# Loading x already transposed, cast on the way, for the keys and values of a hybrid decoder layer

## The edit

The host hands over x a second time, as `x_kvT`: for each group of 512 rows, 128 feature rows by 8 chunks by 512 x rows, in f32. GpSimd issues one transfer of it per group, which converts f32 to bf16 on its way into `xTg`; `xTg` has three buffers instead of two. The cast `xb`, TensorE's transposes and VectorE's eviction into `xTg` are gone. The loads of `xt` remain, for ScalarE's sums of squares. `vtmp` now lies in the memory of `scr`, with the waits that this needs.

```diff
--- before.py
+++ after.py
@@ -93,6 +93,7 @@
         D[name] = nc.dram_tensor(name, list(shape), dt, kind="ExternalInput").ap()
 
     din("x_kv", [8192, 1024])
+    din("x_kvT", [16, 128, 8, 512])
     din("x_own", [16, 128, 1024])
     din("x_halo", [32, 1024])
     din("p_own", [16, 128, 256])
@@ -165,6 +166,7 @@
 
 
     NXT = 3
+    NXG = 3
     xt = [A("xt%d" % i, [128, 1024], F32) for i in range(NXT)]
     cosK = A("cosK", [128, 64, 32], F32)
     sinK = A("sinK", [128, 64, 32], F32)
@@ -184,9 +186,8 @@
     ni_t.append(ni_t[0])
     A.at = setup_from
     wst.append(A("wst_b", [128, 1504], F32))
-    xb = [A("xb%d" % i, [128, 1024], BF16) for i in range(2)]
     sqj = A("sqj", [128, 1024], BF16)
-    xTg = [A("xTg%d" % i, [128, 8, 512], BF16) for i in range(2)]
+    xTg = [A("xTg%d" % i, [128, 8, 512], BF16) for i in range(NXG)]
     ssqx = [A("ssqx%d" % i, [128, 4], F32) for i in range(2)]
     rstdx = [A("rstdx%d" % i, [128, 4], F32) for i in range(2)]
     csts = [A("cst%d" % i, [128, 4, 192], F32) for i in range(2)]
@@ -195,7 +196,7 @@
     ssqc = A("ssqc", [128, 4], F32)
     ssqps = [A("ssqp%d" % i, [128, 4], F32) for i in range(2)]
     rstdc = A("rstdc", [128, 4], F32)
-    vtmp = A("vtmp", [128, 4, 128], F32)
+    vtmp = scr[:, 0:512].rearrange("p (a b) -> p a b", a=4)
     ssqkn = A("ssqkn", [128, 4, 4], F32)
     krg = A("krg", [128, 4, 64], F32)
     ra = A("ra", [128, 4, 64], F32)
@@ -280,6 +281,7 @@
 
 
     x_in = [signal("x_landed%d" % i) for i in range(NXT)]
+    xT_in = [signal("x_columns_landed%d" % i) for i in range(NXG)]
     c_in = signal("constants_landed")
     l_in = signal("masks_and_halo_landed")
     w_in = [signal("weights_landed%d" % i) for i in range(2)]
@@ -402,7 +404,6 @@
         job()
 
         def ld_x(t):
-            sp.wait_ge(*kD.at("xb", t - NXT))
             sp.wait_ge(*kA.at("sq", t - NXT))
             sp.dma_start(out=xt[t % NXT][:], in_=D["x_kv"][t * 128:(t + 1) * 128, :]).then_inc(
                 *x_in[t % NXT].landed(t))
@@ -429,27 +430,18 @@
 
     def pe_kv(pe):
         def front(G):
-            for tq in range(4):
-                t = 4 * G + tq
-                yield
-                ptr = bkb(t % 2).rearrange("p (c t) -> p c t", c=8)
-                pe.wait_ge(*kD.at("xb", t))
-                if t >= 2:
-                    pe.wait_ge(*kD.at("xTg", t - 2))
-                for c in range(8):
-                    mmi = pe.transpose(out=ptr[:, c, :], in_=xb[t % 2][:, c * 128:(c + 1) * 128], identity=idb[:])
-                mmi.then_inc(*kE.post("xT", t))
+            for _ in range(8):
                 yield
 
         def back_a(G):
-            pe.wait_ge(*kD.at("xTg", 4 * G + 3))
+            pe.wait_ge(*xT_in[G % NXG].at(G))
             for tq in range(4):
                 b = bk[2 + tq // 2]
                 if G and tq % 2 == 0:
                     pe.wait_ge(*kA.at("cst", G - 1, tq + 1))
                 for c in range(8):
                     mmi = pe.matmul(b[:, (tq % 2) * 192:(tq % 2) * 192 + 192],
-                                    lhsT=xTg[G % 2][:, c, tq * 128:(tq + 1) * 128], rhs=w_kv[:, c, :],
+                                    lhsT=xTg[G % NXG][:, c, tq * 128:(tq + 1) * 128], rhs=w_kv[:, c, :],
                                     start=c == 0, stop=c == 7)
                 mmi.then_inc(*kE.post("pcv", G, tq))
                 if tq % 2:
@@ -579,23 +571,8 @@
                 ins = dve.tensor_scalar(out=dst, in0=wst[k % 2][:, lo:hi], scalar1=gain, scalar2=None, op0=ALU.mult)
             ins.then_inc(*kD.post("job", k))
 
-        def f_sc(t):
-            dve.wait_ge(*x_in[t % NXT].at(t))
-            if t >= 2:
-                dve.wait_ge(*kE.at("xT", t - 2))
-            dve.tensor_copy(out=xb[t % 2][:], in_=xt[t % NXT][:]).then_inc(*kD.post("xb", t))
-
         def front(G):
-            if G >= 2:
-                dve.wait_ge(*kE.at("pcv", G - 2, 3))
-            for tq in range(4):
-                t = 4 * G + tq
-                if t + 1 < NT:
-                    f_sc(t + 1)
-                yield
-                dve.wait_ge(*kE.at("xT", t))
-                dve.tensor_copy(out=xTg[G % 2][:, :, tq * 128:(tq + 1) * 128],
-                                in_=bkb(t % 2).rearrange("p (c t) -> p c t", c=8)).then_inc(*kD.post("xTg", t))
+            for _ in range(8):
                 yield
 
         def back_a(G):
@@ -605,7 +582,7 @@
                 yield
             dve.wait_ge(*kA.at("cst", G, 3))
             if G:
-                dve.wait_ge(*kD.at("ssqp", G - 1))
+                dve.wait_ge(*kD.at("Vp", G - 1))
             dve.tensor_tensor(out=scr[:], in0=fl(cst[:]), in1=fl(cst[:]), op=ALU.mult).then_inc(*kD.post("scr", G))
             yield
             scr3 = scr[:].rearrange("p (a b) -> p a b", a=4)
@@ -620,13 +597,12 @@
             yield
             yield
             dve.wait_ge(*kA.at("rstd", "c", G))
-            if G:
-                dve.wait_ge(*kD.at("Vp", G - 1))
-            dve.tensor_tensor(out=vtmp[:], in0=cst[:, :, 0:128], in1=bc(rstdc[:], 2, 128),
+            dve.wait_ge(*kD.at("ssqp", G))
+            dve.tensor_tensor(out=vtmp, in0=cst[:, :, 0:128], in1=bc(rstdc[:], 2, 128),
                               op=ALU.mult).then_inc(*kD.post("vtmp", G))
             yield
             dve.wait_ge(*kD.at("vtmp", G))
-            dve.tensor_tensor(out=Vp[:, 4 * G:4 * G + 4, :], in0=vtmp[:], in1=bc(g_ckv_b[:], 1, 4),
+            dve.tensor_tensor(out=Vp[:, 4 * G:4 * G + 4, :], in0=vtmp, in1=bc(g_ckv_b[:], 1, 4),
                               op=ALU.mult).then_inc(*kD.post("Vp", G))
             yield
             yield
@@ -652,12 +628,18 @@
             yield
             yield
             job()
-        f_sc(0)
         kv_rounds(front, back_a, back_b)
         while state[0] < NJ:
             job()
 
     def pool_kv(pool):
+        def ld_xT(G):
+            if G >= NXG:
+                pool.wait_ge(*kE.at("pcv", G - NXG, 3))
+            pool.dma_start(out=xTg[G % NXG][:], in_=D["x_kvT"][G]).then_inc(*xT_in[G % NXG].landed(G))
+
+        for G in range(NXG):
+            ld_xT(G)
         for G in range(NG):
             cst = csts[G % 2]
             cK, sK = cosK[:, 4 * G:4 * G + 4, :], sinK[:, 4 * G:4 * G + 4, :]
@@ -682,6 +664,8 @@
                                op=ALU.add).then_inc(*kP.post("krd", G))
             pool.wait_ge(*kP.at("krd", G))
             pool.tensor_copy(out=krd[:, :, 64:128], in_=krd[:, :, 0:64]).then_inc(*kP.post("krd2", G))
+            if G + NXG < NG:
+                ld_xT(G + NXG)
 
 
     def sp_own(sp, m):
@@ -1602,6 +1586,7 @@
         d = dict(shared)
         d.update(
             x_kv=x[b],
+            x_kvT=f(x[b].reshape(16, 512, 8, 128).transpose(0, 3, 2, 1)),
             x_own=f(xb_[blocks]),
             x_halo=f(halo.reshape(32, 1024)),
             p_own=f(p[0, b].reshape(64, 128, 256)[blocks]),
```

## The computation

```python
def rms_norm(x, g):
    xf = x.astype(jnp.float32)
    y = xf * lax.rsqrt(jnp.mean(xf * xf, axis=-1, keepdims=True) + RMS_EPS)
    return (y * g.astype(jnp.float32)).astype(x.dtype)
...
def hybrid_layer(x, p_i, cos, sin, g_in, w_in, g_cq, w_uq, g_ckv, w_ukv, g_q, g_k,
                 conv_w, g_oa, g_oc, w_o, w_pl, w_plg, g_pl):
    B, S, _ = x.shape
    h = rms_norm(x, g_in)
    proj = h @ w_in
...
    c_q, c_kv, k_pe, z_a, cb, cc, cx, z_c = jnp.split(proj, splits, axis=-1)

    q = (rms_norm(c_q, g_cq) @ w_uq).reshape(B, S, N_HEADS, QK_DIM)
    kv = (rms_norm(c_kv, g_ckv) @ w_ukv).reshape(B, S, N_HEADS, NOPE_DIM + V_DIM)
    k_nope, v = kv[..., :NOPE_DIM], kv[..., NOPE_DIM:]
    k = jnp.concatenate(
        [k_nope, jnp.broadcast_to(k_pe[:, :, None, :], (B, S, N_HEADS, ROPE_DIM))], axis=-1)
    q = rms_norm(q, g_q)
    k = rms_norm(k, g_k)
...
    o_attn = causal_block_attention(q, k, v).reshape(B, S, ATTN_WIDTH)
    y_attn = rms_norm(o_attn * jax.nn.silu(z_a), g_oa)

    u = causal_depthwise_conv(cc * cx, conv_w)
    y_conv = rms_norm(cb * u * jax.nn.silu(z_c), g_oc)

    x = x + jnp.concatenate([y_attn, y_conv], axis=-1) @ w_o

    gate = jax.nn.sigmoid(rms_norm(x, g_pl) @ w_plg)
    return x + gate * (p_i @ w_pl)
```

## Baseline

| | |
|---|---|
| time, median of 3 runs | 1707.93 us (1706.45 to 1709.1) |
| profiled execution | 1705.72 us, span 1703.8 us on the slowest core |
| the keys/values stage | about 65 to 345 us of the span |
| busy in the span | PE 64%, DVE 56%, ACT 56%, POOL 4% |
| L440, PE, transposes of xb | x512, 46.9 us busy |
| L500, ACT, squares of xt | x64, 67.6 us busy, 32.6 us idle before it for the load of xt |
| granted TensorE clock, core 0 | 0.807 |

### One profiled run, no edit

How to read it: one execution, slowest core, us unless ns; L and a number is a source line. 1 busy time by engine, 2 the same in 40 slices (tenths; PEclk the granted TensorE clock), 3 DMA queues, 4 the chain that set the end, 5 groups by cost and what they waited for, 6 DMA issues and landing times.

```text
span 1703.8 us, 24156 instructions; the slowest of 8 cores (1691.6 to 1703.8 us)
## 1 busy us (share of the span) xinstructions
PE 1098.0 (64%) x6060; PEld 595.3 (35%) x6060; DVE 947.5 (56%) x1560; ACT 945.9 (56%) x1668; POOL 74.8 (4%) x144
## 2 busy tenths in 40 slices
PE   0254455533866754679776457999675387999776
PEld 0243344321533322334432223444332153444332
DVE  4476677536465324468632355888322647888722
ACT  0355567634365443359744425998343438999744
POOL 1021223300000000000000000000000000000000
PEclk9977667655878876689888658999776688999888
DMA  2455544110052110000001100000012000000001
GB/s 68 145 179 212 217 143 142 50 50 1 1 173 81 56 65 10 1 1 2 32 28 66 37 1 1 1 1 1 32 56 75 0 1 1 2 1 1 32 28 53
DMA packets 27156, 87.15 MB, mean 51 GB/s; under 512 B 4464, under 2 KB 7792, under 8 KB 27024
## 3 DMA queue, kind: packets, MB, share of 16 engines
q1 hardware_dynamic: 27024, 85.61, 14.8%
HBM read 77.21 MB, written 8.39 MB: 50 GB/s over the span
## 4 chain that ended last, share of the span: by engine, by line
PE 35%; DVE 26%; ACT 19%; issue 11%; DMA 7%; DVEq 1%; ACTq 1%; SPq 1%; POOLq 0%
DVE racc L1174 10%; ACT pt L1153 5%; PE bk L1201 4%; DMA xt<-x_kv 4%; PE bk L1134 4%; PE bk L1108 4%; PE bk L1233 3%; PE bk L1110 3%; PE bk L1263 3%; DMA xo<-x_own 2%; PE bk L955 2%; DVE ssqkn L642 2%; PE bk L451 2%; PE bk L959 1%; PE bk L769 1%
## 5 line engine op out<-in xcount | busy, mean ns | idle before, releaser
L1153 ACT ACTIVATE pt<-bk,zerob,rstdk 128x512 bf16<-128x512 f32 (+3 forms) x640 | 421.2, 723 | 54.0 <-DVE racc L1174 14.9
L1174 DVE TENSOR_TENSOR racc<-racc,pt 128x512 f32<-128x512 f32 (+3 forms) x624 | 380.5, 610 | 77.1 <-ACT pt L1153 15.5
L1134 PE MATMUL bk<-pt,Vp 128*128 128x512 bf16 (+3 forms) x640 | 223.3, 349 | 35.0 <-ACT pt L1153 30.3
L1108 PE MATMUL bk<-QpT,KcT 128*128 128x512 bf16 (+3 forms) x640 | 228.0, 356 | 18.4 <-POOLq L305 13.8
L1110 PE MATMUL bk<-QrT,KrT 128*128 128x512 bf16 (+3 forms) x640 | 227.8, 356 | 0.0
L1134 PEld LDWEIGHTS bk<-pt,Vp 128*128 128x128 bf16 x640 | 62.0, 97 | 197.6 <-issue 187.2
L500 ACT ACTIVATE sqj<-xt 128x1024 bf16<-128x1024 f32 x64 | 67.6, 1057 | 47.9 <-DMA xt<-x_kv 32.6
L1201 PE MATMUL bk<-w_o,idb 128*128 128x512 bf16 x256 | 92.2, 524 | 0.0
L1108 PEld LDWEIGHTS bk<-QpT,KcT 128*128 128x128 bf16 x640 | 63.6, 99 | 50.6 <-issue 27.4
L1110 PEld LDWEIGHTS bk<-QrT,KrT 128*128 128x128 bf16 x640 | 62.7, 98 | 23.7 <-issue 5.4
L332 ACT ACTIVATE gt<-bk,zerob 128x512 f32<-128x512 f32 x32 | 21.8, 682 | 87.8 <-PE bk L1263 87.8
(11 more groups left out here) (210 smaller groups left out, 1890.1 us busy)
## 6 DMA issues: line engine op xcount, KB each, us to landing
xt<-x_kv SPq DMA_DIRECT2D x64, 512.0 KB, 5.1
xo<-x_own SPq DMA_DIRECT2D x16, 512.0 KB, 4.1
xr<-x_own SPq DMA_DIRECT2D x16, 512.0 KB, 4.1
out_own<-outst SPq DMA_DIRECT2D x16, 512.0 KB, 2.9
wst<-w_in SPq DMA_DIRECT2D x8, 752.0 KB, 6.4
wst_b<-w_in SPq DMA_DIRECT2D x8, 752.0 KB, 5.5
wst<-w_o SPq DMA_DIRECT2D x8, 512.0 KB, 4.4
wst<-w_plg SPq DMA_DIRECT2D x8, 512.0 KB, 4.0
```

Of the source, the lines that this page charges most:

```text
L1108: pe.matmul(ps[:, c0:512], lhsT=KcT[:, kb * 128:(kb + 1) * 128], rhs=QpT[:, h, c0:512], start=True, stop=False)
L1134: mmi = pe.matmul(bk[4 + h % 2][:, c0:512], lhsT=Vp[:, kb, :], rhs=pt[it % NPT][:, c0:512], start=kb == 0, stop=kb == nk - 1)
L1153: act.activation(out=pt[it % NPT][:, c0:512], in_=bk[it % 4][:, c0:512], func=AF.Exp, scale=rstdk[:, kb, h:h + 1], bias=zerob[:]).then_inc ...
L1174: dve.tensor_tensor(out=rc[:, c0:512], in0=rc[:, c0:512], in1=pt[it % NPT][:, c0:512], op=ALU.add).then_inc(*tD.post("racc", m, it))
```

## Measured

The edit cost 2.8% of the run time.

The changed kernel takes 1755.63 us (median of 4 runs, 1751.97 to 1759.04) against 1707.45 us (1706.45 to 1709.1): ratio 1.0281, 95% interval 1.0258 to 1.0303. It is slower by 48 us.

A forecast was written before the change was run, and what follows sets the result against it. The added transfer in the keys/values stage was taken to set the sum: 79 MB at 285 GB/s, 277 + 23 = 300 us against 280, some 20 us more. Forecast 1727 us, between 1688 and 1785.

The forecast's parts named there:

- The start of the stage: Start of the keys/values stage: given no term of its own; the stage was summed only as a whole, 277 + 23 us.
- What the change gives: Keys/values rounds: cast, eviction and eight transposes removed; perhaps 2 us per round free where VectorE and TensorE are on the chain.
- VectorE's 5.6 us per round: Keys/values rounds: VectorE work removed, one cast and one eviction per tile, 0.71 + 0.68 us.
- That the wait for the x tile stays and lengthens: Keys/values rounds: ScalarE still squares x rows, so the 7 to 8 us tile wait stays; the tile queues behind the 2 MB block.
- the mean rate of 285 GB/s: Keys/values stage: 79 MB at 285 GB/s, taken because transfers bunch and the tile queues; 277 us.
- 23 us that carry nothing: End of the keys/values stage: nothing is loaded for 23 us, added to the transfer time.
- The rate at a full share: Keys/values stage: best stretch, 246 GB/s at share 0.74, scaled to an estimated 332 GB/s; 79 MB then take 238 us.
- The way to a faster kernel: Keys/values stage: 2 MB loads fill gaps between x tiles, each of sixteen rounds gives up 1.5 us: 1684 us; chance faster 0.28.

## Afterwards

### Why the prediction named the right side and too small a loss

**The main cause.** The change adds 2 MB of f32 reads per round in a stage whose rounds already waited for a transfer. On the chain of waits stands one 512 KB tile of x, whose load goes out within 2.2 us of the 2 MB block and of two parts of the weights; the tile lands after about 12 us instead of 7. With 13 of the 16 blocks left out the kernel took 1699 us, with 15 left out 1689 us, against 1756 with all. Of the 48 us lost, about 28 came back when only the place of the block's issue in the round was changed (ratio 1.0116 against 1.0281), and about 38 when x tiles had a fourth buffer (1.0058).

The start of the stage and its rounds can be told apart by the 16 ssqkn of the stage (VectorE's sums for the norms of the keys), one per group. Two lines of that view, core 0, before and after (count, ns, first and last start):

```profile
L642 DVE TENSOR_REDUCE ssqkn<-sqk x16: 2272/2279/2285, 104.7 to 341.0; 128x16 f32<-128x2048 bf16 x16
L618 DVE TENSOR_REDUCE ssqkn<-sqk x16: 2272/2277/2285, 121.5 to 385.3; 128x16 f32<-128x2048 bf16 x16
```

| core 0, us | first | last | between |
|---|---|---|---|
| before | 104.7 | 341.0 | 236.3 |
| changed | 121.5 | 385.3 | 263.8 |
| changed, block issued earlier in the round | 123.4 | 357.0 | 233.6 |
| changed, fourth buffer for x tiles | 118.3 | 354.6 | 236.3 |
| changed, 13 blocks left out | 121.3 | 341.5 | 220.2 |
| changed, 15 blocks left out | 104.7 | 319.5 | 214.8 |

On the mean of the eight cores the last column is 235, 265, 234, 235, 217 and 218. So on core 0 the rounds cost 27 us, the larger part, and the start 17. Either cure for the collision of block and tile brought the rounds back to the time of before, and what was left of the loss is the start. The rounds didn't get faster than before, as they did without the blocks, because of volume: with four buffers the DMA engines stood at share 0.99 from 130 to 226 us.

**What the change gives.** Said in the prediction: perhaps 2 us per round, where VectorE and TensorE are on the chain. Shown: with 13 blocks left out a round that loads weights took 16.0 us against 18.2, so 2 us is right there; after the weights a round took 14.5 against 14.8. With one block alone the kernel was at 0.9904 of before (0.9875 to 0.9932). VectorE's 5.6 us per round were mostly in the shadow of other waits. The gain is real, some 16 us, and was more than paid back: the other 15 blocks cost about 64 us (1.0281 - 0.9904).

**That the wait for the x tile stays and lengthens.** Right, and it is the mechanism. But the prediction named it and gave it no term in its sum; it only lowered the mean rate for it.

**The step that failed: the mean rate of 285 GB/s.** The prediction took the stage as a volume over a rate: 79 MB at 285 GB/s are 277 us, and with 23 us that carry nothing 300 us. The stage took about 335 us (65 to 400), of which 23 carry nothing: 79 MB in 312 us are 253 GB/s. The rate at a full share was not what failed. It was estimated at 332 GB/s; what was read at share 0.99 came to 402 GB/s in 12 us of one round, to 314 in the first 32 us (66 to 98) and to 317 in 96 us with four buffers. Even at 314 GB/s the 79 MB take 252 us and the stage 275, less than the 280 of before. But the mean busy share of the DMA engines in the stage was 0.67 on core 0: the engines were full while the chain waited for its tile and then partly idle, since three buffers tie the loads to the rounds. That the forecast lay on the slower side is owed to a lowered rate and not to a term for the waits.

What stood in its place, on core 0: while weights are loaded the tile on the chain came 4.4 us later per round (11.7 us on its way against 7.3, mean of seven waits), less the 2 us that the change gives, which made 16 us over six rounds; the rounds from there on lost 12, the start 17. Together they are the 44 us by which the last ssqkn came later.

**The start of the stage** was put at nothing. Three blocks, for which 6 MB are read, go out together with the first x tiles of the stage: on core 3 the fourth tile was 19.7 us on its way and the sixth 29.7. The first ssqkn comes 17 us later than before on core 0, and with only one block at the start it comes as early as before. Spacing the blocks out gave nothing (ratio 1.028), and two blocks fewer gave 11 us; so it is their volume that costs here, and not only their order.

**The way to a faster kernel** (blocks fill the gaps between x tiles): it didn't happen, since nothing steers them into the gaps. Issued elsewhere, or with a deeper ring of buffers, they did fill them, and the kernel was still 1.2% and 0.6% slower than before.

**Still open:** whether both cures at once, with a shorter start, would make the change pay; and what x_kvT handed over as bf16 would give, which would halve its reads. Neither was run, nor was the block issued by another engine than GpSimd.

### What to carry to other kernels

Replacing an engine's work by a transfer is paid for where the chain already waits for another transfer: list what is issued within a few microseconds of the load that the chain waits for, not only the mean share of the DMA engines. A casting transfer took DMA time here by the bytes it reads, so a second f32 copy cost as much as a plain one. When traffic has to be added, give the load on the chain one more buffer, or issue the bulk transfer when that load has nearly landed: here either brought the rounds back to their old time. Look at the start of the stage by itself, where the prefetched blocks delay the first tiles; no change tried here won more than a small part of that back while all the blocks were loaded (3 of 17 us on core 0, with four buffers).

### What the runs showed of the hardware

Granted TensorE clock: in one round of the changed kernel on core 3 it fell from 0.88 (204 to 206 us) to 0.50 (1.2 GHz of 2.4) from 206 us on, with PE idle, and stayed 0.50 through 216 to 220 us, when PE was at work again. The matmuls with w_kv took 340 ns on average where the same ones took 306 before. The longer waits are the smaller part of that: with 13 of the 16 blocks left out, and the waits back to 7 us, they still took 330 ns. From 66 to 335 us the granted clock was 0.73 before (core 0), 0.68 with those blocks left out (core 6), where TensorE no longer has the transposes, and 0.64 in the changed kernel (core 3). In the whole span the clock fell from 0.807 to 0.794 on core 0.

GpSimd's product krg (128x256) takes 724 ns in the median before and 1495 after, and 1507 with one block too; so the blocks don't slow it. It goes by when it starts. In the kernel before, it took 0.72 or 0.73 us the ten times that VectorE's product scr (128x768) did not run beside it, and 1.51 us the six times that it started within 0.05 us of scr:

```profile
114.45 0.72 POOL L667 TENSOR_TENSOR krg<-cst,g_kr_b 128x256 f32<-128x256 f32 x1 [6.83 <-ACT cst L527]
258.09 1.51 POOL L667 TENSOR_TENSOR krg<-cst,g_kr_b 128x256 f32<-128x256 f32 x1 [7.19 <-ACT cst L527]
```

In the changed kernel it starts just behind scr 15 times of 16:

```profile
205.55 0.96 DVE L586 TENSOR_TENSOR scr<-cst 128x768 f32<-128x768 f32 x1 [5.10 <-ACT cst L519]
205.60 1.49 POOL L649 TENSOR_TENSOR krg<-cst,g_kr_b 128x256 f32<-128x256 f32 x1 [5.97 <-ACT cst L519]
```

The one time that it started 0.35 us ahead of scr (226.48) it took 0.71 us, and scr took 1.18 in place of 0.96. So the one that starts second is the slower, though for VectorE that is one case. What the two share is not shown.

The DMA engines of core 3 read 402 GB/s from 202 to 214 us (2.99 MB on SP's queue and twice 0.92 on GpSimd's). The Trainium skill, "DMA: Bandwidth & Descriptors", section "Where 436 GB/s comes from", gives about 358 GB/s per core as the limit of HBM, half of what the two cores of a pair share. For a stretch this short the measurement lies above it and decides; over 32 and 96 us at share 0.99 the 314 and 317 GB/s measured lie below it. Nothing here shows whether the neighbour was reading at the same time.
